# Twelve token buffers, another order of transfers and six projections moved in an eight-core mixer layer

**Profiler page.** The page is one execution under the profiler, slowest core; times in us unless marked ns, Lnnn a source line. Parts: engine busy times, 40 slices in busy tenths (PEclk is TensorE's granted clock), DMA queues, the critical chain, the costliest instruction groups (busy, mean ns, idle before and its releaser), DMA issues.

```text
span 2167.0 us, 59980 instructions; the slowest of 8 cores (2159.1 to 2167.0 us)
## 1 busy us (share of the span) xinstructions
PE 2021.3 (93%) x21248; PEld 1206.8 (56%) x21248; DVE 1239.1 (57%) x2339; ACT 1617.4 (75%) x1961; POOL 637.7 (29%) x627
## 2 busy tenths in 40 slices
PE   5778999999999999999999999999999989999996
PEld 0554555656565555655566555655565555655552
DVE  1565656666557566756567557856685557532323
ACT  3445998589867998698977897879977897565551
POOL 3533223222322223222233223322332133312323
PEclk9899999999999999999999999999999999999998
DMA  9832212221123113121123103310222012733331
GB/s 283 206 115 81 48 43 50 72 45 36 26 68 71 26 36 62 56 48 41 31 65 60 38 26 69 73 41 24 38 83 44 24 21 72 156 131 122 115 123 71
DMA packets 113409, 153.84 MB, mean 71 GB/s; under 512 B 39522, under 2 KB 86626, under 8 KB 112994
## 3 DMA queue, kind: packets, MB, share of 16 engines
q1 hardware_dynamic: 65956, 121.69, 17.8%
q0 software_dynamic: 47168, 28.32, 9.5%
HBM read 144.33 MB, written 25.58 MB: 78 GB/s over the span
## 4 chain that ended last, share of the span: by engine, by line
PE 77%; DVE 6%; issue 6%; ACT 5%; DMA 2%; POOL 2%; SPq 1%; DVEq 0%; POOLq 0%; ACTq 0%
PE ps_f L1029 36%; PE ps_av L1029 25%; PE ps_s L1029 15%; ACT Et L1244 2%; DMA wa<-w_ada 2%; ACT L1244 1%; DVE avs L1467 1%; DMA yt<-gpost_r 1%; ACT M L1244 1%; DVE att_b L1507 1%; DVE hT L1400 0%; PE ps_f L1138 0%; DVE I L1563 0%; POOL kT L891 0%; DVE rt L1419 0%
## 5 line engine op out<-in xcount | busy, mean ns | idle before, releaser
L1244 ACT ACTIVATE Et<-ps_s 128x1024 bf16<-128x1024 f32 x1168 | 1146.3, 1036 | 402.5 <-PE ps_s L1029 397.7
L1029 PE MATMUL ps_av<-vh,Et 128*128 128x129 bf16 x9216 | 731.1, 222 | 13.5 <-DVE avs L1467 12.9
L1029 PEld LDWEIGHTS ps_av<-vh,Et 128*128 128x128 bf16 x9216 | 533.2, 98 | 258.9 <-issue 254.4
L1029 PE MATMUL ps_s<-qT,kT 64*128 64x256 bf16 x4608 | 456.1, 276 | 35.7 <-ACT Et L1244 28.1
L1029 PEld LDWEIGHTS ps_s<-qT,kT 64*128 64x128 bf16 x4608 | 136.6, 94 | 265.9 <-issue 191.7
L961 POOL TENSOR_TENSOR M<-A 128x512 f32<-128x512 f32 x112 | 126.7, 1131 | 324.3 <-ACT A L1244 324.0
L1029 PE MATMUL ps_f<-hT,wq 128*128 128x512 bf16 x896 | 212.4, 380 | 3.4 <-DVE uf L1549 1.2
L1029 PE MATMUL ps_f<-wq,hT 128*128 128x128 bf16 (+1 forms) x2304 | 155.9, 225 | 2.4 <-issue 0.8
L1029 PEld LDWEIGHTS ps_f<-wq,hT 128*128 128x128 bf16 x2304 | 142.2, 98 | 10.3 <-issue 5.1
L1029 PE MATMUL ps_f<-hT,wx 128*128 128x512 bf16 x576 | 136.5, 381 | 2.4 <-DVE hT L1400 1.1
L1029 PE MATMUL ps_f<-wO,mt 128*128 128x512 bf16 x600 | 137.7, 382 | 0.0
(11 more groups left out here) (141 smaller groups left out, 2474.8 us busy)
## 6 DMA issues: line engine op xcount, KB each, us to landing
tab<-rope SPq DMA_DIRECT2D x96, 512.0 KB, 3.8
xt<-xs SPq DMA_DIRECT2D x32, 512.0 KB, 6.9
wa<-w_ada POOLq DMA_DIRECT2D x8, 1024.0 KB, 12.3
xr<-xs SPq DMA_DIRECT2D x16, 512.0 KB, 4.3
y_s<-yt SPq DMA_DIRECT2D x16, 512.0 KB, 2.9
wq<-w_qkv POOLq DMA_DIRECT2D x8, 768.0 KB, 11.8
mix_d<-lru_b SPq DMA_DIRECT2D x40, 128.0 KB, 1.8
mt<-mix_d SPq DMA_DIRECT2D x5, 1024.0 KB, 8.9
```

The costliest lines, as they stand in the source:

```text
L1029: return e.matmul(out, lhsT=lhsT, rhs=rhs, start=start, stop=stop, skip_group_check=skip)
L1244: return e.activation(out=out, in_=in_, func=func, scale=scale, bias=bias)
```

**Old kernel.**

| what | value |
|---|---|
| median of the runs | 2168.17 us |
| profiled execution: its time / span | 2168.53 us / 2167.0 us |
| slowest / fastest core | 2167.0 / 2159.1 us |
| PE busy | 2021.3 us (93%) |
| ACT busy | 1617.4 us (75%) |
| DVE busy | 1239.1 us (57%) |
| POOL busy | 637.7 us (29%) |
| chain that ended last | PE 77%, DVE 6%, issue 6%, ACT 5%, DMA 2%, POOL 2% |

**Computes.**

```python
def modulation(cond, w_ada, b_ada):
    m = jax.nn.silu(cond) @ w_ada + b_ada
    shift, scale, gate = jnp.split(m, 3, axis=-1)
    return shift, scale, gate

def sublayer(x, shift, scale, gate, ctx_k, ctx_v, h0_f, h0_b, use_rope, layer, ...):
    h = rms_norm(x, g_pre) * (1.0 + scale) + shift
    p = h @ w_in
    q, k, v, g_att, x_lru, g_lru = jnp.split(p, SPLITS, axis=-1)
    ...                                  # rotary q, k; cached keys and values ahead
    o = diff_attention(q, k_all, v_all, lam)          # 8 heads, two maps each
    att = (rms_norm(o, g_subln) * (1.0 - lam_init)).reshape(B, T, D_ATT) * jax.nn.silu(g_att)
    u = centred_conv(x_lru, conv_w, conv_b)
    a_f, b_f = lru_coeffs(u, w_r[0], b_r[0], w_i[0], b_i[0], lru_lam[0])
    a_b, b_b = lru_coeffs(u, w_r[1], b_r[1], w_i[1], b_i[1], lru_lam[1])
    lru = (linear_scan(a_f, b_f, h0_f, False) + linear_scan(a_b, b_b, h0_b, True)) * jax.nn.silu(g_lru)
    out = jnp.concatenate([att, lru], axis=-1) @ w_out
    x_new = x + gate * rms_norm(out, g_post)
    ...
```

**Modification.** Token buffers `xt` become twelve; three of them lie in space that the later stages use. A token transfer waits until TensorE has done so many pieces of the modulation product (`s_pe_mod`): tiles 0 to 3 for one piece, 4 to 7 for three, 8 and 9 for five, 10 and later for all eight. The column products of one block of 512 are issued behind the next block's rows, and those of the last block behind the transposes of group 0. V and X of chunks 4, 5 and 6 are no longer projected in the first stage but in units 7 to 18. The order tables of all five engines are new throughout; of these only the head of TensorE's is shown.

```diff
-NXT = 8
+NXT = 12
...
@@ PE_ORDER (unit number, then projections; units below -10 are token groups 0 to 8, as unit + 20) @@
--18 PK0.0a PQ0.0b V0.0a; -17 Q0.0b X0.0a PT0.0b; -16 K0.0a V0.1b X0.1a; -15 V0.2b X0.2a V0.3b; -14 X0.3a V0.4b X0.4a; -13 V0.5b X0.5a CK0.0b;
--12 V0.6a X0.6b PT0.1a; -1 X0.7a; 1 G0.0b; 2 K0.1a; 3 K0.2b; 4 MT0.0a; 5 K0.3b; 7 C0.7a K0.4b; 9 K0.5a; 11 K0.6b; 12 C0.6a; 13 R0.0b K0.7a;
-14 I0.0b; 15 V0.7a; 16 G0.1b; 18 C0.5a; 19 R0.1b; 20 Q0.1a I0.1b; 22 R0.2b C0.4a; 23 I0.2a; 26 C0.3b C0.2a; 28 Q0.2b C0.1a C0.0b; 31 R0.3a;
...
+-19 PK0.0a; -18 PQ0.0b V0.0a; -17 Q0.0b X0.0a; -16 K0.0b V0.1a PT0.0b; -15 X0.1a V0.2b CK0.0a; -14 X0.2b V0.3a; -13 X0.3b PT0.1a; -1 G0.0a;
+1 K0.1b; 3 X0.7a K0.2b; 5 K0.3a; 6 MT0.0b; 7 X0.6a K0.4b; 8 V0.4a; 9 C0.7b K0.5a; 10 V0.5b; 11 X0.5a K0.6b; 12 V0.6a; 13 K0.7b;
+14 C0.6a V0.7b; 15 R0.0a; 16 G0.1b I0.0a; 18 X0.4b; 20 C0.5a Q0.1b; 21 R0.1a; 24 I0.1b R0.2a; 26 C0.4b; 28 I0.2b C0.3a; 30 C0.2a Q0.2b;
...
@@ -433,6 +434,7 @@
     wt = sb("wt", [4, 128], BF16)
     tab = [sb("tab%d" % i, [2, 512], F32) for i in range(2)]
     ckb = sb("ckb", [4, 128], BF16)
+    kt_place = place[0]
     kT = sb("kT", [512 + T_S], BF16)
     qT = sb("qT", [T_OWN], BF16)
     vh = sb("vh", [36, 130], BF16)
@@ -448,6 +450,7 @@
     Et = [sb("Et%d" % i, [2, 512], BF16) for i in range(3)]
     rt1 = sb("rt1", [512], F32)
     rt2 = sb("rt2", [512], F32)
+    after_rt = place[0]
     o_j = sb("o_j", [4, 128], F32)
     osq = sb("osq", [4, 128], F32)
     rden = sb("rden", [4], F32)
@@ -484,16 +487,22 @@
     lsp = sb("lsp", [8, 2], F32)
     one2 = sb("one2", [2], F32)
     modrow = sb("modrow", [2048], F32)
-    wa = [sb("wa%d" % i, [4, 512], F32) for i in range(3)]
-    place[0] = max(place[0], (lru_place + 2 * (T_S + 4 + 2 * 260) + 31) // 32 * 32)
-    xt = [sb("xt%d" % i, [1024], F32) for i in range(NXT)]
-    xn = [sb("xn%d" % i, [1024], BF16) for i in range(4)]
-    sqj = sb("sqj", [1024], BF16)
     ssq = sb("ssq", [36], F32)
     var = sb("var", [36], F32)
     rstd = sb("rstd", [36], F32)
+    wa = [sb("wa%d" % i, [4, 512], F32) for i in range(3)]
+    place[0] = max(place[0], (lru_place + 2 * (T_S + 4 + 2 * 260) + 31) // 32 * 32)
+    xt = [sb("xt%d" % i, [1024], F32) for i in range(9)]
+    xn = [sb("xn%d" % i, [1024], BF16) for i in range(4)]
+    sqj = sb("sqj", [1024], BF16)
     assert place[0] <= nc.sbuf_usable_end
     assert place[0] <= after_lru
+
+    place[0] = kt_place + 2 * 1024
+    xt.append(sb("xt9", [1024], F32))
+    place[0] = after_rt
+    xt += [sb("xt%d" % i, [1024], F32) for i in (10, 11)]
+    assert place[0] <= lru_place
 
 
     place[0] = lru_place
@@ -728,13 +737,15 @@
                 e.dma_start(out=gw, in_=wada_v[:, 4 * x:4 * x + 4, 2048 + r * 128:2176 + r * 128]).then_inc(s_d_gw, 16)
 
             for ti in range(36):
-                if ti == NXT:
+                if ti == 4:
                     for t_, d_ in ((gpre_t, gpre_c), (lam_t.rearrange("p a b -> p (a b)"), lam_v), (gs, gsub_r),
                                    (lvec.rearrange("p a b -> p (a b)"), lru_vec)):
                         e.dma_start(out=t_, in_=d_).then_inc(s_d_par, 16)
                 if ti == 16:
                     load_table(0)
                     load_table(1)
+                if ti in (0, 4, 8, 10):
+                    e.wait_ge(s_pe_mod, {0: 1, 4: 3, 8: 5, 10: 8}[ti])
                 if ti >= NXT:
                     normalised(e, ti - NXT)
                 src = xp[ti * 128:(ti + 1) * 128, :] if ti < 4 else xs[(ti - 4) * 128:(ti - 3) * 128, :]
@@ -744,8 +755,8 @@
             load_table(2)
             load_table(3)
             load_gw(0)
+            border(e, 1)
             kv_store(0, 1)
-            border(e, 1)
 
             def mix_store(h, b):
                 t0 = T_OWN if b == 0 else (b - 1) * 512
@@ -911,9 +922,9 @@
             load_cv(0)
             load_wx(0)
             token_rstd(1)
+            normalise(1)
             e.wait_ge(s_pe_mod, 8)
             e.memset(xl, 0.0).then_inc(s_p_xl0, 1)
-            normalise(1)
             load_wga(0)
             load_wgl(0)
             load_wt(0)
@@ -1039,10 +1050,10 @@
                         i = mm(bank(6 + cb % 2)[0:2, :], cs_a[:, kc, :], wa[pi % 3][:, k4, :], kc == 0, kc == 7)
                     i.then_inc(s_pe_mod, 1)
 
-            def mod_columns():
-
-                e.wait_ge(s_v_row, 4)
-                for oc in range(16):
+            def mod_columns(cb):
+
+                e.wait_ge(s_v_row, cb + 1)
+                for oc in range(4 * cb, 4 * cb + 4):
                     i = mm(bank(5)[:, oc * 2:oc * 2 + 2], modrow[0:2, oc * 128:(oc + 1) * 128], one2[0:2, :], oc == 0, oc == 15, True)
                 i.then_inc(s_pe_col, 1)
 
@@ -1211,13 +1222,16 @@
                     gate_total(k, h)
 
             e.wait_ge(s_v_cs, 2)
-            for cb in range(4):
+            e.wait_ge(s_v_pick, 1)
+            e.wait_ge(s_p_ident, 2)
+            mod_rows(0)
+            for cb in range(1, 4):
                 mod_rows(cb)
-            e.wait_ge(s_v_pick, 1)
-            mod_columns()
-            e.wait_ge(s_p_ident, 2)
+                mod_columns(cb - 1)
             for g in range(9):
                 h_transposes(g)
+                if g == 0:
+                    mod_columns(3)
                 if EARLY[g]:
                     modulated(e, g)
                 for f in EARLY[g]:
@@ -1675,7 +1689,7 @@
             take_rows(2)
             lambdas()
             take_rows(3)
-            e.wait_ge(s_pe_col, 1)
+            e.wait_ge(s_pe_col, 4)
             e.tensor_copy(modAB, bank(5)[:, 0:32].rearrange("p (a b) -> p a b", b=2)).then_inc(s_v_mod, 1)
             e.wait_ge(s_v_mod, 1)
             e.tensor_scalar(modAB[:, 8:16, :], modAB[:, 8:16, :], 1.0, None, ALU.add).then_inc(s_v_mod, 1)
```

More of the change, by code:

```diff
@@ new lines @@
+162 C1.3b G1.1a; 165 R1.3b; 168 I1.3a R1.4b; 170 X1.1a; 171 I1.4a; 174 C1.2b X1.0a; 176 R1.5b; 179 I1.5a C1.1b; 181 C1.0b PK2.0a;
+183 GA1.0b X1.8a PQ2.0b; 188 Q2.0a; 189 MT1.1b; 191 R1.6a; 194 I1.6b R1.7a; 196 G1.2b; 197 I1.7a; 200 R1.8b LG1.0a; 201 I1.8b;
+204 C1.8a PT2.0b; 206 PT2.1a X2.7b; 208 R1.9b; 211 I1.9b; 212 R1.10a; 214 X2.6b; 216 I1.10b R1.11a; 218 LG1.1b; 219 I1.11a; 222 Q2.1b;
+225 MT1.2a G1.3b C2.7a; 227 R1.12a; 230 I1.12b R1.13a; 232 LG1.2b; 234 I1.13a; 238 LG1.3b X2.5a; 240 LG1.4a C2.6b; 242 R2.0b;
@@ new lines @@
+989 roots7.4; 991 G6.4; 992 LG7.4; 1002 G7.0; 1003 G7.1; 1006 G7.2; 1007 G7.3; 1010 G7.4; 1053 O0.0; 1056 O0.1; 1059 O1.0; 1063 O1.1;
+1067 O2.0; 1070 O2.1; 1073 O3.0; 1076 O3.1; 1078 O4.0; 1083 O4.1; 1086 O5.0; 1089 O5.1; 1092 O6.0; 1095 O6.1; 1100 O7.0; 1103 O7.1;
+1106 O8.0; 1109 O8.1; 1112 O9.0; 1114 O9.1; 1119 O10.0; 1122 O10.1; 1125 O11.0; 1128 O11.1; 1143 O12.0; 1144 O12.1; 1145 O13.0; 1146 O13.1;
+1147 O14.0; 1149 O14.1; 1152 O15.0; 1155 O15.1; 1169 O16.0 O16.1 O17.0 O17.1 O18.0 O18.1 O19.0 O19.1;
@@ new lines @@
+88 gate0.3 scan0.6; 91 GA0.0 scan0.7; 92 avs0.6 PT1.1; 93 finish0.6; 95 scan0.8; 96 X1.7 gated0.9; 97 lru_out0.0; 98 gated0.10; 101 LG0.1;
+104 gated0.11; 105 X1.6; 107 C1.7 X1.5 scan0.9; 109 X1.4 avs0.7; 110 scan0.10; 111 finish0.7; 113 gate0.4; 114 squares0.3 gated0.12 scan0.11;
+116 Q1.2; 118 apply0.3 QS1.2; 119 C1.6 gated0.13; 120 C1.5 MT0.3 lru_out0.1 scan0.12; 121 scan0.13; 123 LG0.2;
+124 prompt_states0.0 lru_out0.2; 126 gated1.0; 127 avs0.8; 128 CK1.0 finish0.8; 130 LG0.3; 131 lru_out0.3 gated1.1 K1.0; 132 KS1.0 LG0.4;
@@ new lines @@
+133 V1.0 lru_out0.4; 134 K1.1 KS1.1; 135 V1.1; 137 K1.2 KS1.2; 138 V1.2; 139 gate1.0; 140 K1.3 KS1.3; 141 V1.3; 143 K1.4 KS1.4; 144 V1.4;
+145 avs0.9 finish0.9; 146 K1.5; 147 avs1.0 KS1.5; 148 avs1.1 V1.5; 149 squares0.4 K1.6; 151 apply0.4 KS1.6;
+152 V1.6 MT0.4 gated1.2 finish1.0; 153 X1.3 K1.7 finish1.1; 154 KS1.7; 155 V1.7; 156 C1.4; 157 squares1.0 scan1.0; 159 X1.2 apply1.0;
+160 Q1.3; 162 MT1.0 QS1.3 scan1.1 C1.3; 163 scan1.2; 166 avs1.2 gate1.1; 167 finish1.2; 170 gated1.3; 171 X1.1; 174 gated1.4 C1.2; 175 X1.0;
@@ new lines @@
+176 ga1.0; 180 C1.1; 181 gated1.5 C1.0 ga1.1; 183 PK2.0 avs1.3 GA1.0 finish1.3 X1.8; 184 PQ2.0; 185 squares1.1; 187 scan1.3; 188 apply1.1;
+189 Q2.0; 191 MT1.1 QS2.0; 192 scan1.4; 194 scan1.5; 196 gated1.6; 199 gate1.2; 200 gated1.7; 201 avs1.4; 202 finish1.4;
+204 LG1.0 gated1.8 taps2.0; 205 C1.8; 206 PT2.0 scan1.6; 208 X2.7 scan1.7; 211 PT2.1; 212 scan1.8; 214 lru_out1.0 gated1.9; 215 X2.6;
+218 gated1.10; 219 avs1.5; 220 finish1.5; 222 LG1.1 squares1.2 gated1.11; 223 Q2.1; 225 apply1.2 QS2.1 MT1.2 scan1.9; 227 C2.7 gate1.3;
@@ new lines @@
+228 scan1.10; 230 lru_out1.1; 231 scan1.11; 232 gated1.12; 235 LG1.2; 236 lru_out1.2; 238 avs1.6 finish1.6 gated1.13 X2.5; 239 LG1.3;
+240 lru_out1.3 scan1.12; 242 C2.6 LG1.4; 243 scan1.13; 245 prompt_states1.0; 246 lru_out1.4; 247 X2.4 gated2.0; 248 C2.5;
+255 avs1.7 gated2.1 finish1.7; 257 X2.3 squares1.3; 258 Q2.2; 260 QS2.2 apply1.3; 263 MT1.3; 267 gate1.4; 268 C2.4; 269 gated2.2; 270 X2.2;
```

(87 more changed lines are left out.)

389 lines of the change are left out of this document (140 added, 249 removed).

**After the run.** Faster: a run takes 0.5% less time than it did.

The changed kernel takes 2156.41 us (five runs, 2155.53 to 2158.39) where the kernel before takes 2167.81 us (five runs, 2166.61 to 2244.91): a ratio of 0.995 with an interval of 0.9934 to 0.9966, about 11 us less, and no change by the 2% measure. Executions in which the cores of one die had a lower clock than the others, as in the one of 2244.91 us, are left out of every ratio and of the medians of the experiments.

The account below looks back on a forecast made before the run. The prediction took TensorE to bound the kernel past its first stage. From 2168 us it took off 22 us for an earlier end of that stage and added 11 us for projections run later: 2157 us, range 2146 to 2171.

Parts of the forecast that it names:

- What bounds the kernel past the first stage, TensorE: After the first stage: TensorE is the bound, busy for 384.57 of 400 us.
- Modulation 13 us earlier: First stage: modulation at 53 us instead of 66, by earlier weights, fewer products on the path and column products under transfers.
- Loop 9 us shorter by buffers and fewer projections: First stage's nine token groups: twelve buffers keep transfers fed, six projections leave; of 11.3 us about 9 get through.
- 11.3 us given back: After the first stage: the six moved projections run where TensorE has almost no idle time, costing 11.3 us.
- Some us either way: All later units: their rewritten orders add an uncertainty of some us in either direction.
- The other side: Transfers pace the loop, stage gains only 9 us; crowded first head waits some 8 us beside its 11: 2178 us.

**Why the total came out as predicted, and its steps did not.**

The kernel became 11.4 us faster (2167.81 to 2156.41 us). The main cause is the first stage, which ends 12.7 us earlier: the first scores product starts at 140.5 instead of 153.2 us, medians of eight cores. Of this, 6.2 us come from the modulation and 6.5 us from the loop of token groups behind it. The modulation is ready earlier because the last weights that TensorE waits for land 3 us earlier and the column products no longer stand in one block behind them (0.8 to 2.6 us). In the loop TensorE has 11.6 us less to do. What the moved projections cost in the heads (4 to 6 us) takes most of the loop's gain back, and the new later orders add 3 to 5 us. The forecast was 2157 us, from 22 us gained in the stage and 11.3 us paid back, with nothing for the later orders. The stage gained 12.7 us and head 0 paid 4.4 back, both far less than forecast, and the later orders were a term of their own; so the total is right by cancellation, which was luck.

- **What bounds the kernel past the first stage, TensorE: right.** There it is busy for 387 of 400 us in the changed kernel too.
- **Modulation 13 us earlier: the step that failed.** It is ready 6.2 us earlier (60.3 instead of 66.5 us). The prediction's three terms were 4 us for weights that land earlier, half of 9.97 us of products off the path, and 4 us of column products. Measured on the median core they are 3.0 us, 0.7 us and 2.6 us, the last one 0.8 us against another execution of the old first stage. The second is the one that failed. What was read as the landing of the last weights, 50.06 us, is that of the seventh of eight pieces, and the 9.97 us are the products of the seventh and the eighth. Both still follow that landing in the new kernel, in 8.61 us on its slowest core. The first term came close, but not for its reason: with tiles 0 to 9 not held back the modulation was ready at 59.2 us, so putting the weights ahead of them brought nothing. There are three weight buffers, each refilled only after its use, and TensorE, which starts 5 us earlier, then waits 7.5 us for the fourth piece. What differs from the old kernel in that run too is that tiles 10 and later wait for the whole product, where the old kernel had issued four token transfers just ahead of the last two weight pieces; whether that brings the 3 us is likely, but not isolated.
- **Loop 9 us shorter by buffers and fewer projections: mis-sized.** From the modulation to the first scores are 80.2 us instead of 86.7, 6.5 us less. TensorE's busy time in the loop fell by 11.6 us (62.5 to 50.9 us), about the whole price of six projections (11.3 us), but its idle time rose by 4.6 us (24.3 to 28.9 us). With the changed stage but all twenty projections the loop took 86.3 us. Eight buffers in place of twelve made it 3.9 us longer, of which a part goes with a lower granted clock on six of the cores. One thing that the prediction did not see holds the loop back: GpSimd's fill of `xl`, now behind its normalisation, fell on VectorE's first normalisation of the loop and stretched it from 0.75 to 5.40 us. With the fill moved back TensorE's wait fell from 6.64 to 2.77 us and the loop from 80.2 to 77.7 us. TensorE's clock is not such a term for the median core: between 110 and 130 us it was 0.83 to 0.84 where it had been 1.00, and a projection there took 2.73 instead of 1.89 us, but over the whole loop it was 0.87 after and 0.88 before. On the slowest core it was 0.83 after and 0.90 before.
- **11.3 us given back: mis-sized.** The same work came back, TensorE being busy 10.0 us longer in head 0, but the head took only 4.4 us longer. Between two kernels that differ in the six projections and the orders up to unit 164 it was 6.1 us. The prediction took the average of TensorE's busy time for the place where the work lands. Right behind the barrier TensorE waited 5.3 us in one piece for rotated keys, and its waits for them fell from 5.7 to 1.2 us once more projections lie there. Between those two kernels the move cost what it had saved, 6.1 us for 6.1 us.
- **"Some us either way" for the later orders: they were a term.** The kernel before with only the orders from unit 165 on exchanged needs 1741.3 us for heads 1 to 7 and the output instead of 1746.0 us. The changed kernel with the old orders there needs 1743.9 instead of 1741.3 us. Which step of the orders does it is open.
- **The other side** (the transfers pace the loop, so that the stage gains 9 us, and the crowded head 0 makes keys late, 2178 us): the opposite happened in head 0, where the wait for the keys shrank from 5.7 to 1.2 us. The stage gained 12.7 us, and on its slowest core no token transfer stood on the path of the loop, on core 0 one of 10.5 us did, as one of 13.3 us had before.

**What to carry to other kernels.**

Work that is moved costs what the place it lands in lets it cost: here 11.3 us of projections made a head 4.4 us longer, since an idle stretch of 5.3 us lay there. Look for one in the timeline before charging the work in full, and check in the same way whether the place it left was bound by it. Giving the weights priority over the first ten token tiles helped nothing here, since their own three buffers were refilled only after their use, and that set the pace. The hold on the later tiles was never taken back alone, which shows how easily a second effect hides in such a step. A change that also rewrites schedules elsewhere needs a run with only the schedules exchanged, since the 3 to 5 us from there can pass for a gain of the named change. And a clock read from one stretch says little: at 110 to 130 us it had fallen, over the whole loop it had not.
